# VectorE and ScalarE take their steps in a new order, and three more slots join the weight ring, in a hybrid encoder block on 8 cores

### What is the reference?

```python
def mixer_block(x, ...):                       # x: (1, 512, 1024), two such sequences
    u = rms_norm(x, norm_mix)
    q, k, v, z, xbc, dt_raw, gate_raw = split(u @ w_in)
    y_attn = windowed_gqa(q, k, v, attn_sink) @ w_br_attn          # |t-s| <= 128, 16 heads
    y_ssm = ssd_branch(xbc, z, dt_raw, ...) @ w_br_ssm             # conv, forward + backward scans, gated norm
    g = sigmoid(gate_raw)
    return (g[..., :1024] * y_attn + g[..., 1024:] * y_ssm) @ w_out

x = x + mixer_block(x)
x = x + cross_attention(x, mem)                # 4 heads into 256 memory tokens
x = x + (silu(u @ w_gate) * (u @ w_up)) @ w_down   # u = rms_norm(x), hidden 2816
y = rms_norm(x, norm_final)
```

### Which lines change?

TensorE's and GpSimd's instructions keep their order; their programs, and SyncE's, are now written out as flat lists instead of loops. ScalarE's and VectorE's steps are split (one step for one row, one offset, one term) and listed in a new order; `high` and `low` take one weight unit each. Three slots join the ring earlier than the four in the tokens' place: one where the SSM gain row lay, at the memory tokens; one where the turned y lay, at the fourth unit of memory keys; one where the gates lay, at the third unit of the cross query. The four in the tokens' place join at unit `gu 1 0`, one later than before. SyncE also issues a few small loads at another place in the list: the gain row of the last norm now stands ahead of `gu 6 0` (before: ahead of `gu 2 0`).

```diff
-GROWS = U["gu", 0, 0] + 1
-SLOT, BEFORE = [], []
+JOINS = {U["mem",]: ("gain", [NR_RAW]), U["mk", 3]: ("turned_y", [NR_RAW + 1]),
+         U["wq", 2]: ("gates", [NR_RAW + 2]), U["gu", 1, 0]: ("tokens", list(range(NR_RAW + 3, NR_RAW + 3 + NR_MORE)))}
+SLOT, BEFORE, JOINED = [], [], {}
+_queue, _last = list(range(NR_RAW)), {}
 for _u in range(NU):
-    if _u < GROWS:
-        SLOT.append(_u % NR_RAW)
-        BEFORE.append(_u - NR_RAW if _u >= NR_RAW else None)
-    elif _u < GROWS + NR_MORE:
-        SLOT.append(NR_RAW + _u - GROWS)
-        BEFORE.append(None)
-    else:
-        BEFORE.append(_u - NR_RAW - NR_MORE)
-        SLOT.append(SLOT[BEFORE[-1]])
+    if _u in JOINS:
+        JOINED[_u] = JOINS[_u][0]
+        _queue = JOINS[_u][1] + _queue
+    _s = _queue.pop(0)
+    SLOT.append(_s)
+    BEFORE.append(_last.get(_s))
+    _last[_s] = _u
+    _queue.append(_s)
...
+    late = Region(nc, ctx, "late", 3 * UW)
+    m.gain_ssm, m.gates = late.take(2 * D), late.take(2 * D)
+    m.yt_hi, m.yt_lo = late.take(2, XT, P, split=True), late.take(2, XT, P, split=True)
+    late.again()
+    gain_slot, gate_slot, turned_slot = [late.take(UW) for _ in range(3)]
+    m.raw += [gain_slot, turned_slot, gate_slot]
+    late.again()
+    gain_slot, gate_slot, turned_slot = [late.take(UW, split=True) for _ in range(3)]
+    m.w_lo += [gain_slot, turned_slot, gate_slot]
...
+    def unit(*name):
+        u = U[name]
         if BEFORE[u] is not None:
             sp.wait_ge(sem["w_used"], BEFORE[u] + 1)
-        elif u == GROWS:
-
+        if JOINED.get(u) == "gain":
+            sp.wait_ge(sem["y_gained"], GROUPS)
+        elif JOINED.get(u) == "turned_y":
+            sp.wait_ge(sem["w_used"], U["wb", GROUPS - 1, 1] + 1)
+        elif JOINED.get(u) == "gates":
+            sp.wait_ge(sem["turn_done"], TURN["merged", 1] + 1)
+        elif JOINED.get(u) == "tokens":
             sp.wait_ge(sem["co_done"], 2)
...
-        U["gate", 3, 0]: [load_memory_gain], U["mk", 2]: [load_resid], U["wo", 0]: [lambda: load_gain("g_cross", None)],
-        U["wc", 0]: [lambda: load_gain("g_ffn", 2)], U["gu", 2, 0]: [lambda: load_gain("g_final", 4)],
-    }
-    for u in range(NR_RAW, NU):
-        for extra in before.get(u, []):
-            extra()
-        unit(u)
...
+    unit("gate", 2, 1)
+    load_memory_gain()
+    unit("gate", 3, 0)
+    unit("gate", 3, 1)
+    unit("wb", 3, 0)
+    unit("wb", 3, 1)
+    unit("mem")
+    unit("mk", 0)
+    unit("mk", 1)
+    load_resid()
+    unit("mk", 2)
+    unit("mk", 3)
...
+    unit("wq", 1)
+    unit("wq", 2)
+    unit("wq", 3)
+    unit("mv", 2)
+    unit("mv", 3)
+    unit("wc", 0)
+    unit("wc", 1)
+    load_gain("g_ffn", 2)
+    unit("wc", 2)
+    unit("wc", 3)
+    unit("gu", 0, 0)
+    unit("gu", 0, 1)
+    unit("gu", 1, 0)
+    unit("gu", 1, 1)
+    unit("gu", 2, 0)
+    unit("gu", 2, 1)
+    unit("down", 0)
+    unit("gu", 3, 0)
+    unit("gu", 3, 1)
+    unit("down", 1)
+    unit("gu", 4, 0)
+    unit("gu", 4, 1)
+    unit("down", 2)
+    unit("gu", 5, 0)
+    unit("gu", 5, 1)
+    unit("down", 3)
+    load_gain("g_final", 4)
+    unit("gu", 6, 0)
...
+    def high(self, act, u):
 
         m, sem = self.m, self.sem
+        act.wait_ge(self.landed[SLOT[u]], LANDED[u])
+        if u >= NR_HI:
+            act.wait_ge(sem["w_used"], u - NR_HI + 1)
+        act.activation(m.w_hi[:, u % NR_HI], m.raw[SLOT[u]], ACT.Copy).then_inc(sem["w_hi_ready"], 1)
+
+    def low(self, dve, u):
 
         m, sem = self.m, self.sem
+        dve.wait_ge(sem["w_hi_ready"], u + 1)
+        dve.tensor_tensor(m.w_lo[SLOT[u]], m.raw[SLOT[u]], m.w_hi[:, u % NR_HI].bitcast(F32),
+                          ALU.subtract).then_inc(sem["w_lo_dve"], 1)
...
-    lo(U["k",] + 2)
-    rest_keys(0)
-    rest_keys(1)
-    mask(p)
-    log_decay(p)
-    lo(U["v",] + 2)
-    both_ways(p)
-    decayed(p)
-    lo(U["gate", 0, 0] + 2)
-    add_offsets(p)
-    lo(U["gate", 0, 1] + 2)
-    finish_y(p)
-    lo(U["gate", 3, 0] + 1)
-    rest_y(p)
-    lo(U["mem",] - 1)
...
+    rest_y(2)
+    convolve(3, 5)
+    unit("wb", 2, 0)
+    log_decay(3)
+    unit("wb", 2, 1)
+    unit("v")
+    rest_keys(0)
+    mask(3)
+    rest_keys(1)
+    both_ways(3)
+    unit("gate", 0, 0)
+    unit("gate", 0, 1)
+    decayed(3)
+    read_offset(3, 0)
+    unit("gate", 1, 0)
+    unit("gate", 1, 1)
+    read_offset(3, 1)
+    unit("gate", 2, 0)
+    read_offset(3, 2)
+    join_offsets(3)
+    unit("gate", 2, 1)
+    unit("gate", 3, 0)
+    finish_y(3)
+    gate_y(3)
+    unit("gate", 3, 1)
+    rest_y(3)
+    branch_rms()
+    unit("wb", 3, 0)
+    unit("wb", 3, 1)
+    memory_mean()
+    memory_rstd()
+    scale_memory(0)
+    scale_memory(1)
+    unit("mk", 0)
...
+    unit("gu", 2, 0)
+    unit("gu", 2, 1)
+    product_hidden(1)
+    unit("down", 0)
+    low_hidden(0)
+    unit("gu", 3, 0)
+    unit("gu", 3, 1)
+    unit("down", 1)
+    low_hidden(1)
+    product_hidden(2)
+    unit("gu", 4, 0)
+    product_hidden(3)
+    low_hidden(2)
+    unit("gu", 4, 1)
+    unit("down", 2)
+    unit("gu", 5, 0)
...
```

More of the change, by code:

```diff
@@ L472, in sync_program @@
         sp.dma_start(dram["y"][:, c], m.xn[:, c]).then_inc(sem["y_stored"], 16)
+    tokens(0)
+    load_identity()
+    tokens(1)
+    tokens(2)
+    tokens(3)
+    load_token_gain()
+    first_half()
+    unit("x", 0, 0)
+    load_constants()
+    load_taps()
+    load_step_weights()
+    unit("x", 0, 1)
+    load_rows()
+    unit("q", 0, 0)
+    unit("q", 0, 1)
+    load_reach()
+    unit("q", 1, 0)
+    unit("q", 1, 1)
+    unit("bc", 0)
+    unit("z", 0, 0)
+    unit("z", 0, 1)
+    load_branch_gain()
@@ new lines, in sync_program @@
+    unit("x", 1, 0)
+    unit("x", 1, 1)
+    unit("bc", 1)
+    unit("z", 1, 0)
+    store_sums()
+    load_sums(0)
+    unit("z", 1, 1)
+    load_sums(1)
+    unit("x", 2, 0)
+    unit("wb", 0, 0)
+    unit("wb", 0, 1)
+    unit("x", 2, 1)
+    unit("bc", 2)
+    unit("z", 2, 0)
+    unit("z", 2, 1)
+    load_sums(2)
+    unit("x", 3, 0)
+    unit("wb", 1, 0)
+    unit("wb", 1, 1)
+    unit("x", 3, 1)
+    unit("bc", 3)
+    unit("z", 3, 0)
+    unit("z", 3, 1)
+    load_sums(3)
+    unit("k")
@@ L473, in sync_program @@
+    unit("gu", 10, 1)
+    unit("down", 8)
+    unit("down", 9)
+    unit("down", 10)
+    store_result(0)
+    store_result(1)
     sp.wait_ge(sem["y_stored"], 32)
@@ L892, in tensor_program, with cross_out @@
         mm.then_inc(sem["co_done"], 1)
-    for i in range(4):
+    def cross_out(i):
         if i % 2 == 0:
@@ new lines, in tensor_program @@
+    project(1, 2)
+    offsets(0, 0)
+    offsets(0, 1)
+    offsets(0, 2)
+    project(1, 3)
+    conv_turn(1, 0)
+    project(1, 4)
+    conv_turn(1, 1)
+    project(1, 5)
+    diagonal(0)
+    conv_turn(1, 2)
+    own_columns("z", 1, 0)
+    conv_turn(1, 3)
+    own_columns("z", 1, 1)
+    conv_turn(1, 4)
+    turn_y(0)
+    project(2, 0)
+    states(1, 0)
+    states(1, 1)
+    states(1, 2)
+    project(2, 1)
+    correlate(1)
+    branch(0, 0)
+    branch(0, 1)
+    project(2, 2)
+    offsets(1, 0)
@@ new lines, in tensor_program @@
+    offsets(1, 1)
+    offsets(1, 2)
+    project(2, 3)
+    conv_turn(2, 0)
+    project(2, 4)
+    conv_turn(2, 1)
+    project(2, 5)
+    diagonal(1)
+    conv_turn(2, 2)
+    own_columns("z", 2, 0)
+    conv_turn(2, 3)
+    own_columns("z", 2, 1)
+    conv_turn(2, 4)
+    turn_y(1)
+    project(3, 0)
+    states(2, 0)
+    states(2, 1)
+    states(2, 2)
+    project(3, 1)
+    correlate(2)
+    branch(1, 0)
+    branch(1, 1)
+    project(3, 2)
+    offsets(2, 0)
+    offsets(2, 1)
+    offsets(2, 2)
@@ new lines, in tensor_program @@
+    project(3, 3)
+    conv_turn(3, 0)
+    project(3, 4)
+    conv_turn(3, 1)
+    project(3, 5)
+    diagonal(2)
+    conv_turn(3, 2)
+    own_columns("z", 3, 0)
+    conv_turn(3, 3)
+    own_columns("z", 3, 1)
+    conv_turn(3, 4)
+    turn_y(2)
+    keys(0)
+    states(3, 0)
+    states(3, 1)
+    states(3, 2)
+    keys(1)
+    correlate(3)
+    branch(2, 0)
+    branch(2, 1)
+    values(0)
+    values(1)
+    offsets(3, 0)
+    offsets(3, 1)
+    offsets(3, 2)
+    own_columns("gate", 0, 0)
@@ new lines, in tensor_program @@
+    own_columns("gate", 0, 1)
+    diagonal(3)
+    own_columns("gate", 1, 0)
+    own_columns("gate", 1, 1)
+    own_columns("gate", 2, 0)
+    own_columns("gate", 2, 1)
+    own_columns("gate", 3, 0)
+    turn_y(3)
+    own_columns("gate", 3, 1)
+    branch(3, 0)
+    branch(3, 1)
+    turn_memory(0, 0)
+    turn_memory(0, 1)
+    scores(0, 0)
+    turn_memory(1, 0)
+    turn_memory(1, 1)
+    scores(0, 2)
+    memory_keys(0, 0)
+    scores(0, 4)
+    memory_keys(0, 1)
+    scores(0, 6)
+    memory_keys(1, 0)
@@ new lines, in tensor_program @@
+    cross_scores(0)
+    cross_scores(1)
+    memory_values(3)
+    turn_cross_probs(0)
+    turn_cross_probs(1)
+    cross_attend(0)
+    cross_attend(1)
+    cross_out(0)
+    cross_out(1)
+    cross_out(2)
+    cross_out(3)
+    turn_ffn(0)
+    turn_ffn(1)
+    gate_up(0, 0)
```

(563 more changed lines are left out.)

1262 lines of the change are left out of this document (593 added, 669 removed).

### What does the profiler show before the change?

The page is one execution under the profiler, slowest core; times in us unless marked ns, Lnnn a source line. Parts: engine busy times, 40 slices in busy tenths (PEclk is TensorE's granted clock), DMA queues, the critical chain, the costliest instruction groups (busy, mean ns, idle before and its releaser), DMA issues.

```text
span 590.1 us, 6817 instructions; the slowest of 8 cores (576.8 to 590.1 us)
## 1 busy us (share of the span) xinstructions
PE 536.1 (91%) x2637; PEld 436.3 (74%) x2637; DVE 435.5 (74%) x458; ACT 347.6 (59%) x409; POOL 72.9 (12%) x122
## 2 busy tenths in 40 slices
PE   1999899999999999967798799989989989999995
PEld 1777787787779777855786588978879867677774
DVE  1857985996889678985967797427774587878885
ACT  4847484456536464627455776445666567666773
POOL 0300022322332233341200000000000000000000
PEclk9999978888888889998799999999999989999998
DMA  8946846067306912491549962128877569999970
GB/s 236 318 126 175 254 143 145 0 149 279 103 41 93 333 44 101 68 332 38 205 157 277 337 228 72 72 108 285 292 248 281 186 211 303 342 345 339 343 316 36
DMA packets 18672, 117.43 MB, mean 199 GB/s; under 512 B 2192, under 2 KB 2640, under 8 KB 5968
## 3 DMA queue, kind: packets, MB, share of 16 engines
q1 hardware_dynamic: 18640, 117.00, 61.5%
HBM read 116.43 MB, written 0.56 MB: 198 GB/s over the span
## 4 chain that ended last, share of the span: by engine, by line
PE 44%; DMA 20%; DVE 16%; issue 9%; ACT 8%; POOL 1%; SPq 1%; DVEq 0%; ACTq 0%; POOLq 0%
DMA ring<-w_all_dram 14%; PE ps L370 13%; PE ps L374 12%; PE ps L373 12%; DVE work L1490 6%; DVE ring L351 5%; ACT w_hi L334 4%; DMA tokens<-w_all_dram 4%; ACT work L942 2%; PE ps L786 2%; PE ps L571 2%; DMA ring<-mem_dram 2%; DMA work<-x_all_dram 1%; DVE work L1508 1%; POOL work L1318 1%
## 5 line engine op out<-in xcount | busy, mean ns | idle before, releaser
L351 DVE TENSOR_TENSOR ring<-ring,w_hi 128x2048 fp32r<-128x2048 f32 x82 | 187.2, 2289 | 57.1 <-ACT w_hi L334 56.7
L334 ACT ACTIVATE w_hi<-ring 128x2048 fp32r<-128x2048 f32 x82 | 157.2, 1919 | 63.7 <-DMA ring<-w_all_dram 38.6
L370 PE MATMUL ps<-tokens,w_hi 128*128 128x512 f32 (+2 forms) x272 | 105.6, 388 | 2.8 <-DVE tokens L1410 1.3
L373 PE MATMUL ps<-tokens,w_hi 128*128 128x512 f32 (+2 forms) x272 | 100.0, 368 | 0.0
L374 PE MATMUL ps<-tokens,ring 128*128 128x512 f32 (+2 forms) x272 | 100.0, 367 | 0.0
L1490 DVE SCALAR_TENSOR_TENSOR work<-work,taps,work 128x512 f32<-128x512 f32 (+1 forms) x96 | 86.6, 902 | 13.9 <-POOL work L1318 11.2
L942 ACT ACTIVATE work<-ps 128x512 f32<-128x512 f32 (+4 forms) x92 | 49.6, 558 | 70.3 <-PE ps L374 56.6
L370 PE MATMUL ps<-w_hi,work 128*128 128x512 f32 x164 | 67.8, 413 | 7.3 <-DVE ring L351 3.0
L370 PE MATMUL ps<-w_hi,tokens 128*128 128x256 f32 (+1 forms) x168 | 60.9, 363 | 6.8 <-DVE ring L351 6.8
L370 PEld LDWEIGHTS ps<-tokens,w_hi 128*128 128x128 f32 x272 | 54.9, 202 | 14.8 <-issue 6.8
L374 PE MATMUL ps<-w_hi,work 128*128 128x512 f32 x164 | 65.2, 398 | 0.0
(11 more groups left out here) (193 smaller groups left out, 769.8 us busy)
## 6 DMA issues: line engine op xcount, KB each, us to landing
ring<-w_all_dram SPq DMA_DIRECT2D x82, 1024.0 KB, 9.4
tokens<-w_all_dram SPq DMA_DIRECT2D x16, 1024.0 KB, 20.1
work<-sums_dram SPq DMA_DIRECT2D x8, 512.0 KB, 8.1
work<-x_all_dram SPq DMA_DIRECT2D x4, 512.0 KB, 8.7
ring<-w_all_dram SPq DMA_DIRECT2D x2, 512.0 KB, 11.1
gain_ssm<-g_ssm_dram SPq DMA_DIRECT2D x1, 1024.0 KB, 10.9
ring<-mem_dram SPq DMA_DIRECT2D x1, 1024.0 KB, 10.4
work<-reach_dram SPq DMA_DIRECT2D x1, 576.0 KB, 22.9
```

Source lines behind the costliest of these rows:

```text
L334: act.activation(m.w_hi[:, u % NR_HI], m.raw[SLOT[u]], ACT.Copy).then_inc(sem["w_hi_ready"], 1)
L351: eng.tensor_tensor(m.w_lo[SLOT[u]], m.raw[SLOT[u]], m.w_hi[:, u % NR_HI].bitcast(F32), ALU.subtract).then_inc(sem["w_lo_dve"], 1)
L370: mm = pe.matmul(out, l_hi, r_hi, start=start, stop=False)
L373: pe.matmul(out, l_hi, r_lo, start=False, stop=False)
```

### How fast was the old version?

| | us |
|---|---|
| median of 3 runs | 591.06 (589.41 to 591.39) |
| the profiled execution's own time | 591.87 |
| its span, slowest core (core 4) | 590.1 |
| spans of the 8 cores | 576.8 to 590.1 |
| TensorE busy | 536.1 (91%) |
| VectorE busy | 435.5 (74%) |
| ScalarE busy | 347.6 (59%) |
| HBM read | 116.43 MB |

### Faster or slower?

New time over old: 0.9391, so faster.

The changed kernel takes 560.61 us (median of 4 runs, 553.44 to 565.84) beside 590.46 us before (4 runs), 29.9 us less, where 13 were forecast; the time lies below the forecast range. Two of its four runs were slow, with some cores at a granted clock of 0.93 to 0.95 and times of 565.7 and 565.8 us, so the ratio, 0.9391 (95% interval 0.9348 to 0.9435), and the times that are compared from here on are medians of fast runs: for this kernel 554.5 us, 36.0 us less than before. The profiled execution was the fastest of the four, 553.44 us, and its trace shows 36 us less than the one before on the same core.

A forecast was written before the change was run, and what follows sets the result against it. From 480 us on the weight stream was taken to bound the kernel. From 591 us, 8 (FFN), 3 (low-part waits) and 2 (output, query and cross attention chains) came off: 578 us, range 568 to 588.

The forecast's parts named there:

- the FFN's term: FFN, 107.7 us long: with the weight stream 9 us ahead, TensorE could do it in 99; 8 us taken off.
- the second pause of the DMA engines: Ahead of the FFN, around 474 to 481 us: extra slots and the later last gain row close some 6 us.
- The term for the stages between the memory keys and the FFN: Output, query and cross attention: 2 us off their chains, besides 3 us from halving the rest of the low-part waits.
- The step on the memory load: Memory tokens: their load comes no earlier, as its new slot waits for the last gained y, made after three more low parts.
- The term for the scans: Scan groups: little gained, as TensorE is busy 49.4 of 50 us on the slowest core, its clock at 0.81.
- The fear about the clock: FFN: the denser weight stream lowers the granted clock, so only half of the FFN's gain comes back.
- The rival: Later steps stop TensorE 3 us per scan group and a lower clock halves the FFN's gain: 595 us; slower: 0.09.

### Why was the prediction wrong?

**The direction was right, and the size of the FFN's term nearly so.** The forecast took 8 us off the FFN by a weight stream 9 us ahead. The FFN lost 7.0 us on core 3 (6.3 as a mean of the 8 cores), and the second pause of the DMA engines ahead of it is gone. The reason was half right: with the new order but the old ring the FFN takes 98.4 us, with the new slots 95.8, and before it took 102.1. So the slots bring 2.6 us, and the other 3.7 us come with the rest of the change: the last gain row's load moved behind four FFN steps, or the order of the steps in the FFN. These two were not taken apart. The pause itself is gone with the old ring too, so it was not the slots that closed it. In the kernel's time the slots can't be told from nothing: 553.9 us without them, 554.5 us with them. The forecast's 107.7 us of the FFN began with VectorE's last steps ahead of it; from its first matmul to its last it took 102.8 us on that core.

**The term for the stages between the memory keys and the FFN was about right.** The forecast gave 5 us to shorter waits for low parts and to the chains of output, query and cross attention; that stretch lost 4.6 us (mean of the 8 cores).

**The step on the memory load was right.** The forecast said that it would not come earlier. On core 3 it is issued 23 us after TensorE has come to the gates, before it was 19, and from the gates to the memory keys TensorE needs 41.3 us where it needed 39.8.

**The term for the scans was wrong, and it is the main one.** The forecast read on the slowest core that TensorE was busy for 49.4 of 50 us at a clock of 0.81 and concluded that little was to be gained in the scans: 3 us for all waits on low parts together. In fact the new order of VectorE's and ScalarE's steps ahead of the memory tokens is the main cause of the outcome: with the old order put back there alone, and everything else new, the kernel took 585.0 us, 30.5 us more than the 554.5 us of the whole change, whose gain is 36.0 us in all. Of the 30.5 us the order from the start to the end of the scan groups is worth 19.6 and that from the keys to the memory tokens 10.9 (574.1 us with the old order in the first part only).

The step that failed is the reading of TensorE's busy time as its limit. On core 4 the slow clock stretched the matmuls until they filled the waits. On core 3, at a clock of 0.93, TensorE was busy for 45.45 us of the same 50 us, from 100 to 150 us, and core 3 came to the keys at 255.5 us, core 4 at 260.7 us: the clock of core 4 cost it only 5 us. From the first group to the gates TensorE stood idle on core 3 for 21.5 us before and for 9.3 us after, waiting for VectorE's and ScalarE's steps.

VectorE's work, too, was not a fixed sum. In the old order GpSimd's products of the own block, 1.9 to 2.4 us each, ran beside convolutions and log-decays. A log-decay of eight steps took 5.47 us in place of 2.18, a convolution 6.18 us in place of 3.12. VectorE's same instructions from the first `z` unit to the gates were busy for 186.3 us before and for 174.7 us after. With those products cut to a sixteenth of their columns the kernel before fell from 588.7 to 579.6 us, so the lengthened steps were on its path. But the same cut still takes 7 to 8 us off the changed kernel: its slowest core with a clock above 0.95 took 551.2 us without it and 543.3 with it (582.7 and 572.2 in the kernel before). So steps moved out from beside these products explain an estimated 3 to 5 us of the gain (VectorE's busy time fell by 8.7 us with the cut before and by 3.7 us after), not all that the collision cost.

The rest, most of the 30.5 us, is put down, from the traces alone, to shorter waits of in-order engines for each other and to fewer meetings with GpSimd's other products. Before, VectorE stood for 12.8 us in all, up to 4.3 us at a time, in front of the turned y's low parts, for which ScalarE had not read the high parts (5.8 us after), and for 4.0 us for the keys (1.7 us in two waits after). Against that, its waits for the high parts of weight units grew from 4.7 to 13.2 us, which cost little, as TensorE's waits for low parts fell from 8.4 to 0.7 us: what counts is which step of VectorE TensorE is waiting for. Which of these moves counts for how much was not taken apart, as the two engines' orders depend on each other.

**The fear about the clock did not come true.** The rival named a denser stream that lowers the granted clock in the FFN. There it was 1.00 on core 3 from 440 to 540 us, with the DMA engines up to 99% busy. Over the whole span the clock rose: 0.966 to 0.978 before on the cores without the long stretch at 0.81, 0.982 to 0.994 after. Before, core 3 had this stretch, in which TensorE stood idle for 5.7 of 20 us:

```profile
250.00:270.00 20.00, 14.28 (x52) 9.85 (x51) 13.57 (x11) 11.58 (x16) 7.11 (x5) 0.78 0.63 213
```

Its mean clock is 0.78, with parts of it at 0.5, which is 1.2 GHz, after the idle time; the stretch from the keys to the gates after the change runs at 0.94 with TensorE busy 27.00 of 27 us. So the removed waits may have paid a second time, through the clock; how much of the gain that is was not measured.

**One mechanism that the chain suggested held in small part.** Before, SyncE held back each group's next weight unit until VectorE had finished the decay matrix, and that transfer of 13.83 us lay on the chain of waits. With the unit issued first the kernel before took 584.5 us in place of 589.6, 5 us less where 12 to 18 were expected: VectorE's own list came next on the chain.

### What carries over to other kernels?

Look for a stage's waits on a core at full clock, not at TensorE's busy share on a slowed core. Compare cores of like clock: two medians over unlike ones hid 7 us here. Before taking an engine's busy time as fixed, look at the same instruction's shortest and longest duration: a spread of 0.35 to 1.99 us says that it waits inside, and the order decides beside what it runs. A collision that an order spreads is not yet one that it avoids: take it away in both kernels. A long transfer on the chain proves nothing until it is taken away: the next limit may stand right behind it.

### What did the runs show of the hardware?

VectorE and GpSimd can shut each other out. Steps of a log-decay (128x128, two inputs in SBUF) that met one of GpSimd's two-input products took up to 1.99 us in place of 0.35, two of the eight each time; taps of a convolution took 2.27 to 2.30 us in place of 0.76. VectorE's reads of PSUM (0.68 us) went on beside the same products undisturbed. With the products cut down, the long durations beside them vanished. The added time, 1.5 to 1.6 us, is a little under the products' own 1.9 us, part of which had passed when the step began. The Trainium skill, SBUF — State Buffer, section "SBUF: two separate sides", states that the port pair which the two engines share is "an **exclusive lock**, not a bandwidth split", which a VectorE instruction with two SBUF inputs, against a GpSimd instruction that reads SBUF, or that GpSimd instruction holds for its whole length. By that rule a step waits for the product's end, and the trace agrees: the two products of 1.94 us ended at 277.2 and 279.1 us on core 3, and the two long steps of the log-decay at 277.3 and 279.2. It holds the other way too: beside three of VectorE's low parts, GpSimd's products with the window took 3.09 to 3.18 us in the changed kernel, 1.03 when free, while two of the low parts took 2.96 and 3.13 us in place of 2.28.

The granted clock can hide waits. In the kernel before, a core at 0.81 from 78 to 227 us came to the keys at 260.7 us, only 5.2 us behind one at 0.93 to 0.98 (255.5 us): the slower matmuls filled time in which TensorE would have waited. With the new order and the old ring, where those waits are shorter, two cores at 0.81 until 186 us came to the keys at 248.6 and 253.1 us, the other six at 231.9 to 241.0.
